# A macaron block in float32: weights split into two fp32r parts against weights used whole as the stationary operand

## The chip, the cores and the metric

The kernel runs on the 8 cores of one Trainium2 chip (two dies, cores 0 to 3 and 4 to 7). Every core computes 64 of the 512 tokens and reads all the weights; no data passes between cores. The metric is the device time in microseconds of the slowest core. TensorE's clock has two levels, 1.2 and 2.4 GHz; the profile gives the granted clock as a share of 2.4 GHz, and some stretches of some cores show 0.81.

## The reference

```python
def swiglu(h, w_gate, w_up, w_down):
    return (jax.nn.silu(h @ w_gate) * (h @ w_up)) @ w_down

x = x + 0.5 * swiglu(rmsnorm(x, ffn1_norm), ffn1_w_gate, ffn1_w_up, ffn1_w_down)
p = rmsnorm(x, mix_norm) @ w_in                  # [u | v | z], 512 columns each
u, v = gelu(u), per_head_rmsnorm(gelu(v))
y_a = u * (einsum('hts,bnshd->bnthd', tril(w_s), v) + b_s)     # chunks of 128 tokens
y_b = (causal mean over the last 2/4/8/16 tokens of z - z) @ w_pool[g] * scale
x = x + concat(y_a, y_b) @ w_out
x = x + 0.5 * swiglu(rmsnorm(x, ffn2_norm), ffn2_w_gate, ffn2_w_up, ffn2_w_down)
out = rmsnorm(x, final_norm)
```

All arrays are float32. d_model is 1024, d_ff 2816, SEQ 512, one layer. The weights lie in memory as 76 grains of 128 x 2048 float32 values (1.049 MB each): 33 for the first FFN, 10 for the mixer, 33 for the second FFN.

## The kernel before

A core takes 128 tokens through the first FFN and the mixer's input (its own 64 and the 64 before them, which the mixer looks back on), and its own 64 through the rest. Tokens lie on the partitions of the activations.

**The stream.** SyncE's queue loads grain after grain in the order of `STREAM` into a ring of `RAW` = 7 buffers `w_raw`. 56 grains come as one DMA each (L271), 20 in four pieces of 256 KB (L274). The load of grain n waits until DVE has split grain n - 7.

**The split.** ScalarE (`split_hi`, L474) copies a grain to `w_hi` in fp32r; VectorE (`split_lo`, L655) writes the rest, raw minus hi, to `w_lo`, also fp32r. The activations are split in the same way into `xt`, `ht` and `yt`.

**The products.** TensorE holds 128 x 128 blocks of the activations as the stationary operand and streams 512 columns of weights past them. `window_product` (first FFN, v and z) makes three products of each block, hi by hi, hi by lo and lo by hi (L310 to L312). `own_product` (u, out, second FFN) has hi and lo of 64 tokens side by side in one stationary block and makes two (L317, L318).

**The order.** An FFN goes in `CHUNKS` = 11 chunks of 256 hidden columns. `plan_ffn` sets the order of a step: gate and up of chunk c, turning the hidden values of chunk c - 1 (L361 by transposes in the first FFN, L371 by a product with the matrix `dup` in the second), down of chunk c - 2. ScalarE and VectorE have their own hand-written orders with splits between the steps of the activations.

Products with f32 operands that are not split occur in this kernel too: L371, L420, L427 and L444, each 64 columns streamed past a 128 x 128 block. The program has 44 of them at L371 and 4 at L444.

Of the kernel before, what the change touches and what calls it, by code (L numbers as in the profile page):

```python
# [5 lines left out]
F32 = mybir.dt.float32  # L19
F32R = mybir.dt.float32r  # L20
# [4 lines left out]
CORES = 8  # L25
# [13 lines left out]
KD = D_MODEL // P  # L39
BANK = 512  # L40
FF = BANK // 2
CHUNKS = D_FF // FF
FB = FF // P
MB = D_MODEL // P
GRAIN = 2048
RAW = 7
PARTS = 6
HIDDENS = 3
PIECES = 4
FIRST = 12  # L50
ENDING = 6

MIXER_LOADS = 20


GU_BANK, DOWN_BANK, TURN_BANK, XT_BANK = (0, 1), (2, 3), (4, 5), (6, 7, 4, 5)
V_BANK, Z_BANK, U_BANK, DIFF_BANK, POOLED_BANK, UT_BANK, SPATIAL_BANK = 0, 1, 4, 5, 6, 7, 0
DUP_BANK = 7


GAIN_FFN, GAIN_MIX, GAIN_V, POOL_SCALE, N_COLS = (0, KD), 2 * KD, 3 * KD, 3 * KD + 4, 3 * KD + 8


def plan_ffn(f):


    order = []
    for step in range(CHUNKS + 2):
        if step < CHUNKS:
            order.append(("gate_up", step))  # L70
        if 1 <= step <= CHUNKS:
            order.append(("turn", step - 1))
        if step >= 2:
            order.append(("down", step - 2))
    if f == 1:

        last_turn = ("turn", CHUNKS - 1)
        order.remove(last_turn)
        order.insert(order.index(("turn", CHUNKS - 2)) + 1, last_turn)
    return order  # L80


FFN = [plan_ffn(f) for f in range(2)]


def plan_stream():

    order = []
    for f in range(2):
        for what, c in FFN[f]:  # L90
            if what == "gate_up":
                order += [(what, f, c, 0), (what, f, c, 1)]
            if what == "down":
                order.append((what, f, c))
        if f == 0:
            order += [(name, half) for name in "vzu" for half in range(2)]
            order += [("out", g) for g in (2, 3, 0, 1)]
    return order
# [5 lines left out]
AT = {what: n for n, what in enumerate(STREAM)}  # L104


PIECED = set(range(FIRST)) | {AT["gate_up", 1, 0, h] for h in range(2)} | set(range(N_GRAINS - ENDING, N_GRAINS))


def build_block(nc: bass.Bass, x_win, stream, columns, pool_band, pool_w, spatial_w, spatial_bias, final_gain, out):  # L110
    with ExitStack() as ctx:
# [12 lines left out]
        x_res = sb("x_res", [P, D_MODEL])  # L124
        x_own = sb("x_own", [OWN, D_MODEL])


        xt = sb("xt", [P, KD, 2 * P], F32R)
        ht = sb("ht", [P, HIDDENS, FB, 2 * P], F32R)

        yt = sb("yt", [P, KD, 2 * OWN], F32R)
        HI, LO = slice(0, P), slice(P, 2 * P)
        OWN_HI, OWN_LO, OWN_BOTH = slice(0, OWN), slice(OWN, 2 * OWN), slice(0, 2 * OWN)

        silu = sb("silu", [P, 2, FF])
        hidden = sb("hidden", [P, 2, FF])
        scaled = sb("scaled", [P, 2, BANK])
        square = sb("square", [P, D_MODEL])
        v_gelu = sb("v_gelu", [P, A_WIDTH])

        sums = sb("sums", [P, 5])
        means = sb("means", [P, 4])
        r = sb("r", [P, 4])
        r_dup = sb("r_dup", [P, 2])
# [3 lines left out]
        minus_half = sb("minus_half", [P, A_HEADS])  # L148
        warm = sb("warm", [P, 3])

        cols = sb("cols", [P, N_COLS])

        ones = sb("ones", [P, P])
        ident = sb("ident", [P, P])
        dup = sb("dup", [P, 2, OWN])
        band = sb("band", [P, GROUPS * OWN])
# [3 lines left out]
        gain_bc = sb("gain_bc", [OWN, D_MODEL])  # L160


        z_mix = square[:, A_WIDTH:]
        diff_t, u_gelu = silu[:, 0, :], silu[:, 1, :]
        spatial, y_a = hidden[:, 0, :], hidden[:, 1, :]
        pooled = scaled[:, 1, 0:GROUPS * OWN]
# [4 lines left out]
        ones_set = sem("ones_set")  # L171
        ident_set = sem("ident_set")
        dup_set = sem("dup_set")
        cols_loaded = sem("cols_loaded")
        band_loaded = sem("band_loaded")
# [3 lines left out]
        final_gain_loaded = sem("final_gain_loaded")  # L179
        w_loaded = [sem(f"w_loaded{s}") for s in range(RAW)]  # L180
        piece_loaded = {(n, i): sem(f"piece_loaded{n}_{i}") for n in PIECED for i in range(PIECES)}
        whi_ready = sem("whi_ready")
        wlo_ready = sem("wlo_ready")
        w_used = sem("w_used")
        half_set = sem("half_set")
        masked = sem("masked")
        xt_turned = sem("xt_turned")
        xhi_ready = sem("xhi_ready")
        xlo_ready = sem("xlo_ready")
        squared = sem("squared")  # L190
        half_mean_ready = sem("half_mean_ready")
        mean_ready = sem("mean_ready")
        r_ready = sem("r_ready")
        dup_done = sem("dup_done")
        rdup_ready = sem("rdup_ready")
        scaled_ready = sem("scaled_ready")
        silu_ready = sem("silu_ready")
        hidden_ready = sem("hidden_ready")
        turned = sem("turned")
        hhi_ready = sem("hhi_ready")  # L200
        hlo_ready = sem("hlo_ready")
        bank_done = sem("bank_done")
        lo_added = sem("lo_added")
# [7 lines left out]
        own_hi_ready = sem("own_hi_ready")  # L211
        own_lo_ready = sem("own_lo_ready")
        zmix_ready = sem("zmix_ready")
        diff_done = sem("diff_done")
        diff_ready = sem("diff_ready")
        pooled_done = sem("pooled_done")
        pooled_ready = sem("pooled_ready")
        uscaled_ready = sem("uscaled_ready")
        ut_done = sem("ut_done")
        ugelu_ready = sem("ugelu_ready")  # L220
        spatial_done = sem("spatial_done")
        spatial_step = sem("spatial_step")
        ya_ready = sem("ya_ready")
        yhi_ready = sem("yhi_ready")
        ylo_ready = sem("ylo_ready")
        gained_ready = sem("gained_ready")
        out_ready = [sem(f"out_ready{b}") for b in range(2)]
        out_stored = sem("out_stored")

        def whole(f, c):  # L230

            return CHUNKS * f + c

        def gu_used(f, c):

            return AT["gate_up", f, c, 1] + 1

        def turned_x(k, tokens):

            return ps[:, XT_BANK[k // 2], (k % 2) * tokens:(k % 2 + 1) * tokens]  # L240

        def loaded(n):

            return w_loaded[n % RAW], 16 * sum(m % RAW == n % RAW and m not in PIECED for m in range(n + 1))

        def raw(n, cut=slice(0, GRAIN)):
            return w_raw[:, n % RAW, cut]

        def hi_part(n, cut=slice(0, GRAIN)):
            return w_hi[:, n % PARTS, cut]  # L250

        def lo_part(n, cut=slice(0, GRAIN)):
            return w_lo[:, n % PARTS, cut]

        def splits(n, i=PIECES - 1):

            return sum(PIECES if m in PIECED else 1 for m in range(n)) + (i + 1 if n in PIECED else 1)

        def piece(i):
            return slice(i * BANK, (i + 1) * BANK)  # L260

        block = ctx.enter_context(nc.Block())

        @block.sync
        def _(sp):
            def load(n, pieces=range(PIECES)):
                if n >= RAW:

                    sp.wait_ge(wlo_ready, splits(n - RAW))
                if n not in PIECED:  # L270
                    sp.dma_start(raw(n), stream[n]).then_inc(w_loaded[n % RAW], 16)  # L271
                    return
                for i in pieces:
                    sp.dma_start(raw(n, piece(i)), stream[n, :, piece(i)]).then_inc(piece_loaded[n, i], 16)  # L274

            half = D_MODEL // 2
            sp.dma_start(x_res[:, 0:half], x_win[:, 0:half]).then_inc(x_loaded[0], 16)
            sp.dma_start(cols[:, :], columns).then_inc(cols_loaded, 16)
            load(0, range(1))
            sp.dma_start(x_res[:, half:], x_win[:, half:]).then_inc(x_loaded[1], 16)  # L280
# [3 lines left out]

            sp.dma_start(band[:, :], pool_band).then_inc(band_loaded, 16)
# [6 lines left out]
            sp.dma_start(gain_bc[:, :], final_gain.to_broadcast([OWN, D_MODEL])).then_inc(final_gain_loaded, 16)  # L292
            for n in range(MIXER_LOADS, N_GRAINS):
                load(n)
            for b in range(2):
                sp.wait_ge(out_ready[b], 1)
            sp.dma_start(out, x_own[:, :]).then_inc(out_stored, 16)
            sp.wait_ge(out_stored, 16)

        @block.tensor  # L300
        def _(pe):
            def parts(n, i):

                cut = slice(i * BANK, (i + 1) * BANK)
                return hi_part(n, cut), lo_part(n, cut)

            def window_product(bank, stat, n, i, first, last):

                hi, lo = parts(n, i)
                nc.tensor.matmul(ps[:, bank, :], stat[:, HI], hi, start=first, stop=False)  # L310
                nc.tensor.matmul(ps[:, bank, :], stat[:, HI], lo, start=False, stop=False)  # L311
                return nc.tensor.matmul(ps[:, bank, :], stat[:, LO], hi, start=False, stop=last)  # L312

            def own_product(bank, stat, n, i, first, last):

                hi, lo = parts(n, i)
                nc.tensor.matmul(ps[:, bank, :], stat, hi, start=first, stop=False)  # L317
                return nc.tensor.matmul(ps[:, bank, :], stat, lo, start=False, stop=last)  # L318
# [638 lines left out]
```

## Time and profile before

| | us |
|---|---|
| three runs | 274.11, 274.32, 276.07 |
| median | 274.32 |
| span of the profiled execution, slowest core (core 1) | 272.8 |
| spans of the eight cores | 265.3 to 272.8 |
| TensorE busy in it | 219.2 |
| VectorE busy | 208.9 |
| ScalarE busy | 190.6 |
| weights and inputs read | 81.28 MB |

The time is the device's and holds a little more than the span, which goes from the first instruction to the last. The time of the profiled execution by itself is not among the numbers; the three runs lie 1.3 to 3.3 us above its span, the median 1.5 us.

### The profile page before, as it was taken

Reading aid. Unit: us, or ns where it says so; the run is one execution under the profiler, and the core shown is the slowest. Engines: PE = TensorE matmul, PEld = TensorE weight load, DVE = VectorE, ACT = ScalarE, POOL = GpSimd, SP = SyncE. Lnnn points to the kernel's source line nnn. Section 1 sums busy time; section 2 is a strip of 40 time slices with the busy share of each in tenths; the row PEclk is TensorE's granted clock in tenths of the full one; section 3 lists DMA queues with packets and bytes.
Section 4 is the critical chain, followed back from the end, with each engine's and each line's share of the span. In section 5 each row is a group of like instructions: output and inputs, shape, how many; then the busy total and the mean of one; then the engine's idle time right before and its main releaser. Section 6 shows DMA issues by size and latency. Waiting matters only on the chain.

```text
span 272.8 us, 2750 instructions; the slowest of 8 cores (265.3 to 272.8 us)
## 1 busy us (share of the span) xinstructions
PE 219.2 (80%) x934; PEld 168.6 (62%) x934; DVE 208.9 (77%) x233; ACT 190.6 (70%) x241; POOL 14.1 (5%) x15
## 2 busy tenths in 40 slices
PE   1498887676999599999689876877999967799780
PEld 1376654465787478867468654666777746578660
DVE  1566777647875777888796879989999788886883
ACT  3575866566563757577794868997888686787742
POOL 1000000000004000000006200210000000000000
PEclk9999999886899889999999999799999999979886
DMA  5999999999999999999999998799999999999801
GB/s 66 300 286 256 275 325 309 344 332 347 318 291 371 335 328 344 341 346 341 344 346 305 279 394 309 264 310 300 325 345 364 329 357 342 285 297 300 262 32 38
DMA packets 20781, 81.72 MB, mean 299 GB/s; under 512 B 2464, under 2 KB 2720, under 8 KB 13600
## 3 DMA queue, kind: packets, MB, share of 16 engines
q1 hardware_dynamic: 20768, 81.55, 92.4%
q8 instruction: 7, 0.11, 0.2%
q14 instruction: 6, 0.05, 0.1%
HBM read 81.28 MB, written 0.26 MB: 299 GB/s over the span
## 4 chain that ended last, share of the span: by engine, by line
issue 34%; DMA 32%; DVE 15%; SPq 8%; ACT 6%; PE 3%; POOL 1%; POOLq 0%; ACTq 0%; DVEq 0%
DMA w_raw<-in_stream 32%; DVE w_lo L655 11%; SPq L274 8%; ACT w_hi L474 4%; DVE xt L658 1%; PE ps L310 1%; PE ps L312 1%; PE ps L311 1%; POOL r L866 1%; DVE square L658 1%; DVE x_own L658 1%; ACT L498 0%; ACT xt L474 0%; ACT x_own L474 0%; DVE v_gelu L652 0%
## 5 line engine op out<-in xcount | busy, mean ns | idle before, releaser
L655 DVE TENSOR_TENSOR w_lo<-w_raw,w_hi 128x512 fp32r<-128x512 f32 (+1 forms) x136 | 179.3, 1348 | 42.2 <-ACT w_hi L474 41.5
L474 ACT ACTIVATE w_hi<-w_raw 128x512 fp32r<-128x512 f32 (+1 forms) x136 | 155.0, 1160 | 55.4 <-DMA w_raw<-in_stream 53.2
L310 PE MATMUL ps<-w_hi,xt 128*128 128x512 f32 x104 | 45.0, 433 | 12.4 <-DVE w_lo L655 10.9
L311 PE MATMUL ps<-w_lo,xt 128*128 128x512 f32 x104 | 43.3, 416 | 0.0
L312 PE MATMUL ps<-w_hi,xt 128*128 128x512 f32 x104 | 43.2, 415 | 0.0
L317 PE MATMUL ps<-w_hi,xt 128*128 128x512 f32 x88 | 35.9, 408 | 0.4 <-DVE w_lo L655 0.4
L318 PE MATMUL ps<-w_lo,xt 128*128 128x512 f32 x88 | 35.4, 402 | 0.0
L310 PEld LDWEIGHTS ps<-w_hi,xt 128*128 128x128 f32 x104 | 21.1, 203 | 23.0 <-DVE w_lo L655 12.7
L312 PEld LDWEIGHTS ps<-w_hi,xt 128*128 128x128 f32 x104 | 21.1, 203 | 4.9
L310 PE MATMUL ps<-w_hi,ht 128*128 128x512 f32 x44 | 19.4, 440 | 5.3 <-DVE w_lo L655 4.9
L311 PEld LDWEIGHTS ps<-w_lo,xt 128*128 128x128 f32 x104 | 21.2, 204 | 3.8
L317 PE MATMUL ps<-w_hi,ht 128*128 128x512 f32 x44 | 19.7, 447 | 3.7 <-DVE ht L655 3.7
L317 PEld LDWEIGHTS ps<-w_hi,xt 128*128 128x128 f32 x88 | 17.5, 198 | 4.7 <-DVE w_lo L655 0.8
L318 PEld LDWEIGHTS ps<-w_lo,xt 128*128 128x128 f32 x88 | 17.2, 196 | 3.6
L371 PE MATMUL ps<-dup,scaled 128*128 128x64 f32 x88 | 12.3, 284 | 8.1 <-ACT scaled L474 8.1
L318 PE MATMUL ps<-w_lo,ht 128*128 128x512 f32 x44 | 18.7, 426 | 0.0
L371 PEld LDWEIGHTS ps<-dup,scaled 128*128 128x128 f32 x88 | 11.2, 196 | 11.5 <-ACT scaled L474 11.2
L312 PE MATMUL ps<-w_hi,ht 128*128 128x512 f32 x44 | 18.2, 414 | 0.0
L311 PE MATMUL ps<-w_lo,ht 128*128 128x512 f32 x44 | 18.1, 412 | 0.0
L866 POOL TENSOR_TENSOR r<-means,minus_half 128x1 f32<-128x1 f32 (+1 forms) x4 | 8.4, 2088 | 185.7 <-DVE means L685 96.0
L310 PEld LDWEIGHTS ps<-w_hi,ht 128*128 128x128 f32 x44 | 8.8, 199 | 9.1 <-issue 4.9
L317 PEld LDWEIGHTS ps<-w_hi,ht 128*128 128x128 f32 x44 | 9.1, 207 | 6.5 <-DVE ht L655 4.8
(79 smaller groups left out, 165.5 us busy)
## 6 DMA issues: line engine op xcount, KB each, us to landing
w_raw<-in_stream SPq DMA_DIRECT2D x56, 1024.0 KB, 16.3
w_raw<-in_stream SPq DMA_DIRECT2D x80, 256.0 KB, 13.5
x_res<-in_x SPq DMA_DIRECT2D x2, 256.0 KB, 5.4
w_pool<-in_pool SPq DMA_DIRECT2D x1, 256.0 KB, 18.5
w_spatial<-in_spatial SPq DMA_DIRECT2D x1, 256.0 KB, 18.6
gain_bc<-in_gain SPq DMA_DIRECT2D x1, 256.0 KB, 18.2
out_own<-x_own SPq DMA_DIRECT2D x1, 256.0 KB, 2.9
band<-in_band SPq DMA_DIRECT2D x1, 128.0 KB, 18.4
```

What stands on the lines that cost most here:

```text
L274: sp.dma_start(raw(n, piece(i)), stream[n, :, piece(i)]).then_inc(piece_loaded[n, i], 16)
L310: nc.tensor.matmul(ps[:, bank, :], stat[:, HI], hi, start=first, stop=False)
L311: nc.tensor.matmul(ps[:, bank, :], stat[:, HI], lo, start=False, stop=False)
L312: return nc.tensor.matmul(ps[:, bank, :], stat[:, LO], hi, start=False, stop=last)
L317: nc.tensor.matmul(ps[:, bank, :], stat, hi, start=first, stop=False)
L318: return nc.tensor.matmul(ps[:, bank, :], stat, lo, start=False, stop=last)
L371: last = nc.tensor.matmul(ps[:, TURN_BANK[c % 2], j * OWN:(j + 1) * OWN], scaled[:, c % 2, j * P:(j + 1) * P], dup[:, 0, :], start=True, s ...
L474: return nc.scalar.activation(dst, src, ACT.Copy, scale=scale)
L655: return nc.vector.tensor_tensor(dst, a, hi.bitcast(F32), ALU.subtract)
L658: return nc.vector.scalar_tensor_tensor(out=dst, in0=a, scalar=scalar, in1=b, op0=op0, op1=op1)
L866: nc.gpsimd.tensor_tensor(r[0:rows, norm:norm + 1], means[0:rows, norm:norm + 1], minus_half[0:rows, 0:1], ALU.pow).then_inc(r_ready, 1)
```

## The change

No weight is split. A 128 x 128 block of a grain, as it was loaded, is the stationary operand, and the activations, features on the partitions and tokens along the free axis, stream past it: 128 columns in the first FFN, 80 for z, 64 for u, out and the second FFN. Only v streams weights (512 columns) past an activation block. Each FFN is two passes: 22 grains with the gate and the up block column of 128 hidden values each (16 products a grain), then 11 grains of down, output block by output block. The ring has 19 buffers, freed by TensorE's last product of a grain. The sum of squares of a norm is made by TensorE with one streamed column (`norm_sum`), spread over the partitions by a product with a diagonal (`spread`), and applied after the product. The pooling is done by additions of VectorE. Grains 0 and 75 come in four pieces, all others as one DMA. The output leaves in two DMAs.

```diff
-        w_raw = sb("w_raw", [P, RAW, GRAIN])
-        w_hi = sb("w_hi", [P, PARTS, GRAIN], F32R)
-        w_lo = sb("w_lo", [P, PARTS, GRAIN], F32R)
+        w_raw = sb("w_raw", [P, RING, GRAIN])
...
             def load(n, pieces=range(PIECES)):
-                if n >= RAW:
-                    sp.wait_ge(wlo_ready, splits(n - RAW))
+                if n >= RING:
+                    sp.wait_ge(w_used, n - RING + 1)
...
+            def norm_sum(norm, k):
+                tokens = TOKENS[norm]
+                pe.wait_ge(squared, KD * norm + k + 1)
+                last = nc.tensor.matmul(ps[0:tokens, SUM_BANK, 0:1], square[:, k, 0:tokens], ones[:, 0:1],
+                                        start=k == 0, stop=k == KD - 1)
...
+            def gate_up(f, b):
+                g, tokens = b // 2, P if f == 0 else OWN
+                if b % 2 == 0 and g >= 2:
+                    pe.wait_ge(hidden_ready, chunks(f, g - 2) + 1)
+                n = AT["gate_up", f, b]
+                for side in range(2):
+                    cut = slice((2 * side + b % 2) * tokens, (2 * side + b % 2 + 1) * tokens)
+                    for k in range(KD):
+                        arrived(n, KD * side + k)
+                        if b == 0 and side == 0:
+                            pe.wait_ge(xm_ready, 2 * KD * f + k + 1)
+                        last = nc.tensor.matmul(ps[:, GU_BANK[g % 2], cut], block_of(n, KD * side + k),
+                                                xm[:, k, 0:tokens], start=k == 0, stop=k == KD - 1)
+                last.then_inc(w_used, 1)
...
+            def down(f, j):
+                tokens = P if f == 0 else OWN
+                if j >= 2:
+                    pe.wait_ge(down_read, KD * f + j - 1)
+                for b in range(FB):
...
+                    last = nc.tensor.matmul(ps[:, DOWN_BANK[j % 2], 0:tokens], block_of(n, i % BLOCKS),
+                                            hidden[:, b, 0:tokens], start=b == 0, stop=b == FB - 1)
```

TensorE's order at the start of the first FFN, before (`xt` holds the turned activations, `w_hi` and `w_lo` the split weights; the name after the comma is the stationary operand):

```order
1 L329 MATMUL ps<-ident,x_res 128x128 [waits x_loaded0,ident_set]
2 L329 MATMUL ps<-ident,x_res 128x128 [waits x_loaded0] x3
3 L329 MATMUL ps<-ident,x_res 128x128 [waits x_loaded1] x4
4 L310 MATMUL ps<-w_hi,xt 128x512 [waits xlo_ready,wlo_ready]
5 L311 MATMUL ps<-w_lo,xt 128x512
6 L312 MATMUL ps<-w_hi,xt 128x512
```

and with the change (`xm` is x times the norm's gain, `square` its squares):

```order
1 L269 MATMUL ps<-xm,w_raw 128x128 [waits xm_ready,piece_loaded0_0,ones_set]
2 L269 MATMUL ps<-xm,w_raw 128x128 [waits xm_ready] x3
3 L269 MATMUL ps<-xm,w_raw 128x128 [waits xm_ready,piece_loaded0_1]
4 L269 MATMUL ps<-xm,w_raw 128x128 [waits xm_ready] x3
5 L269 MATMUL ps<-xm,w_raw 128x128 [waits piece_loaded0_2]
6 L269 MATMUL ps<-xm,w_raw 128x128 x3
7 L269 MATMUL ps<-xm,w_raw 128x128 [waits piece_loaded0_3]
8 L269 MATMUL ps<-xm,w_raw 128x128 x3
9 L246 MATMUL ps<-ones,square 128x1 [waits squared] x8
10 L269 MATMUL ps<-xm,w_raw 128x128 [waits w_loaded1]
```

The transposes and the waits for splits are gone; TensorE waits for the loads themselves, and eight one-column products stand behind the first grain.

TensorE's order from the last products of the mixer into the second FFN, before:

```order
509 L317 MATMUL ps<-w_hi,yt 128x512
510 L318 MATMUL ps<-w_lo,yt 128x512
511 L331 MATMUL ps<-ident,x_own 128x64 x8
512 L317 MATMUL ps<-w_hi,xt 128x512
513 L318 MATMUL ps<-w_lo,xt 128x512
```

and with the change (`y_t` is the mixer's output, L269 gate and up, L255 the spread of the norm's factor):

```order
24 L298 MATMUL ps<-xm,w_raw 128x80 x32
25 L298 MATMUL ps<-xm,w_raw 128x64 x32
26 L346 MATMUL ps<-hidden,w_pool 128x64 x4
27 L354 MATMUL ps<-w_spatial,hidden 64x64 x8
28 L312 MATMUL ps<-y_t,w_raw 128x64 x64
29 L269 MATMUL ps<-xm,w_raw 128x64 x16
30 L246 MATMUL ps<-ones,square 64x1 x8
31 L269 MATMUL ps<-xm,w_raw 128x64 x16
32 L255 MATMUL ps<-diag,ones 128x64
33 L269 MATMUL ps<-xm,w_raw 128x64 x320
```

Streams of 512 columns have given way to products of 64, with the eight one-column products 16 products after the start of the second FFN.

## Rows read from the trace of the kernel before

**Rows 1.** The page's busy times and slices.
```profile
PE 219.2 (80%) x934; PEld 168.6 (62%) x934; DVE 208.9 (77%) x233; ACT 190.6 (70%) x241; POOL 14.1 (5%) x15
...
DMA  5999999999999999999999998799999999999801
```

**Rows 2.** The page's costliest groups.
```profile
L655 DVE TENSOR_TENSOR w_lo<-w_raw,w_hi 128x512 fp32r<-128x512 f32 (+1 forms) x136 | 179.3, 1348 | 42.2 <-ACT w_hi L474 41.5
L474 ACT ACTIVATE w_hi<-w_raw 128x512 fp32r<-128x512 f32 (+1 forms) x136 | 155.0, 1160 | 55.4 <-DMA w_raw<-in_stream 53.2
...
L371 PE MATMUL ps<-dup,scaled 128*128 128x64 f32 x88 | 12.3, 284 | 8.1 <-ACT scaled L474 8.1
...
L371 PEld LDWEIGHTS ps<-dup,scaled 128*128 128x128 f32 x88 | 11.2, 196 | 11.5 <-ACT scaled L474 11.2
```

**Rows 3.** Core 1 in stages: us, busy time of each engine, clock, DMA share, GB/s.
```profile
0.00:16.00 16.00, 6.77 (x19) 4.92 (x20) 6.37 (x15) 7.83 (x18) 1.32 (x9) 1.00 0.79 187
16.00:120.00 104.00, 89.85 (x356) 68.59 (x355) 74.41 (x78) 67.62 (x81) 3.33 (x2) 0.93 1.00 323
```

**Rows 4.** What SyncE's queue waited for on core 1.
```profile
SPq L271 <- DVE w_lo L655: 145.0, 53, 7.3
```

**Rows 5.** Core 1's timeline, eight f32 weight loads: start, length, engine.
```profile
156.97 0.97 PEld L444 LDWEIGHTS ps<-dup,scaled 128*128 128x128 f32 x8
```

**Rows 6.** Core 2's timeline, the same products.
```profile
157.41 1.15 PEld L444 LDWEIGHTS ps<-dup,scaled 128*128 128x128 f32 x8
```

**Rows 7.** Core 1's timeline, in the first 16 us.
```profile
8.83 0.63 ACT L474 ACTIVATE w_hi<-w_raw 128x512 fp32r<-128x512 f32 x1 [2.44 <-DMA w_raw<-in_stream]
...
14.16 0.63 PE L310 MATMUL ps<-w_hi,xt 128*128 128x512 f32 x1
...
14.59 0.63 PE L311 MATMUL ps<-w_lo,xt 128*128 128x512 f32 x1
```

**Rows 8.** Core 1's timeline, TensorE on 512 columns from 18.69 us.
```profile
18.69 0.40 PE L312 MATMUL ps<-w_hi,xt 128*128 128x512 f32 x1
...
21.87 0.39 PE L311 MATMUL ps<-w_lo,xt 128*128 128x512 f32 x1
```

**Rows 9.** Spans and mean clocks.
```profile
core 2: 271.5 us, clock 0.879
core 3: 268.7 us, clock 0.869
```

**Rows 10.** Core 0 in stages (columns as in rows 3).
```profile
153.30:156.70 3.40, 2.25 (x30) 1.98 (x29) 3.25 (x5) 0.85 (x3) 0.00 (x0) 1.00 1.03 347
156.70:160.10 3.40, 3.08 (x7) 2.48 (x8) 2.02 (x4) 2.84 (x4) 0.00 (x0) 0.50 1.03 345
160.10:163.50 3.40, 3.40 (x16) 2.76 (x15) 3.40 (x3) 3.40 (x6) 0.00 (x0) 1.00 1.01 306
```

**Rows 11.** Core 1 in stages, between the mixer and the second FFN.
```profile
168.70:172.10 3.40, 0.93 (x9) 0.73 (x9) 3.28 (x8) 1.81 (x7) 0.00 (x0) 1.00 1.02 292
```

**Rows 12.** Core 2 in stages.
```profile
120.00:145.00 25.00, 21.32 (x91) 16.23 (x91) 21.53 (x26) 20.02 (x24) 2.11 (x1) 0.97 0.98 339
...
182.00:262.00 80.00, 76.53 (x322) 63.55 (x321) 70.09 (x69) 63.25 (x77) 0.00 (x0) 0.80 0.94 312
...
254.00:257.40 3.40, 3.33 (x22) 3.00 (x20) 2.99 (x6) 3.31 (x7) 0.00 (x0) 0.81 0.81 312
257.40:260.80 3.40, 3.40 (x15) 2.87 (x14) 3.40 (x9) 3.35 (x10) 0.00 (x0) 0.81 0.14 55
```

**Rows 13.** Core 1's groups, shapes apart: busy time, mean ns.
```profile
L866 POOL TENSOR_TENSOR r<-means,minus_half 128x1 f32<-128x1 f32 x2 | 5.3, 2642 | 71.7 <-DVE means L685 71.7
...
L652 DVE TENSOR_TENSOR hidden<-hidden,silu 128x256 f32<-128x256 f32 x1 | 0.4, 426 | 1.4 <-ACT silu L603 1.4
```

**Rows 14.** Core 1's timeline, the end.
```profile
264.73 0.39 PE L318 MATMUL ps<-w_lo,ht 128*128 128x512 f32 x1
```

More of the change, by code:

```diff
@@ L89, in plan_stream @@
     for f in range(2):
[L90 to L94, printed above, removed]
+        order += [("gate_up", f, b) for b in range(FB)]
+        order += [("down", f, i) for i in range(KD * FB // BLOCKS)]
         if f == 0:
             order += [(name, half) for name in "vzu" for half in range(2)]
-            order += [("out", g) for g in (2, 3, 0, 1)]
+            order += [("out", half, i) for half in "ba" for i in range(2)]
     return order
@@ L222, in build_block, with used, down_finished, block_of @@
         spatial_step = sem("spatial_step")
+        yb_ready = sem("yb_ready")
         ya_ready = sem("ya_ready")
-        yhi_ready = sem("yhi_ready")
-        ylo_ready = sem("ylo_ready")
+        out_a_done = sem("out_a_done")
+        part_ready = sem("part_ready")
+        x2_ready = sem("x2_ready")
         gained_ready = sem("gained_ready")
[L227 to L257, printed above, removed]
+        out_ready = [sem(f"out_ready{h}") for h in range(2)]
+        out_stored = [sem(f"out_stored{h}") for h in range(2)]
+        def used(*what):
+            return w_used, AT[what] + 1
+        def down_finished(f, j):
+            if j == KD - 1:
+                return used("down", f, KD * FB // BLOCKS - 1)
+            return down_done, (KD - 1) * f + j + 1
+        def block_of(n, i):
+            return w_raw[:, n % RING, i * P:(i + 1) * P]
         def piece(i):
             return slice(i * BANK, (i + 1) * BANK)
+        def chunks(f, g):
+            return CHUNKS * f + g
+        half = KD // 2
         block = ctx.enter_context(nc.Block())
@@ L300, in _ @@
+            for h in range(2):
+                sp.wait_ge(out_stored[h], 16)
         @block.tensor
         def _(pe):
[L302 to L312, printed above, removed]
@@ new lines, in _ @@
+            pe.wait_ge(ones_set, 1)
+            for b in range(FB):
+                gate_up(0, b)
+                if b == 0:
+                    for k in range(KD):
+                        norm_sum(0, k)
+                if b == 1:
+                    spread(0)
+            for j in range(KD):
+                down(0, j)
+                if j >= 1:
+                    norm_sum(1, j - 1)
+            for k in range(KD):
+                n, i = AT["v", k // 4], k % 4
+                arrived(n, 4 * i)
+                pe.wait_ge(xm_ready, KD + k + 1)
+                last = nc.tensor.matmul(ps[:, V_BANK, :], xm[:, k, :], w_raw[:, n % RING, piece(i)],
+                                        start=k == 0, stop=k == KD - 1)
+                if i == 3:
+                    last.then_inc(w_used, 1)
+                if k == 3:
+                    norm_sum(1, KD - 1)
@@ new lines, in _ @@
+            spread(1)
+            by_channel("z", Z_BANK, P - ZT)
+            by_channel("u", U_BANK, P - OWN)
+            pe.wait_ge(pool_loaded, 16)
+            pe.wait_ge(diff_ready, 1)
+            for g in range(GROUPS):
+                last = nc.tensor.matmul(ps[:, POOLED_BANK, g * OWN:(g + 1) * OWN], w_pool[:, g * P:(g + 1) * P],
+                                        diff[:, g, :], start=True, stop=True)
+            last.then_inc(pooled_done, 1)
+            pe.wait_ge(masked, 1)
@@ new lines, in _ @@
+            pe.wait_ge(vnorm_ready, 1)
+            for q in range(PAIRS):
+                for e in range(2):
+                    head = 2 * q + e
+                    last = nc.tensor.matmul(
+                        ps[e * HEAD_DIM:(e + 1) * HEAD_DIM, SPATIAL_BANK, q * OWN:(q + 1) * OWN],
+                        v_gelu[:, head * HEAD_DIM:(head + 1) * HEAD_DIM],
+                        w_spatial[:, head * OWN:(head + 1) * OWN], start=True, stop=True)
+            last.then_inc(spatial_done, 1)
@@ new lines, in _ @@
+            pe.wait_ge(yb_ready, 1)
+            out_half("b", range(4, KD), (OUT_B_BANK,))
+            pe.wait_ge(ya_ready, 1)
+            out_half("a", range(0, 4), OUT_A_BANK)
+            for b in range(FB):
+                gate_up(1, b)
+                if b == 0:
+                    for k in range(KD):
+                        norm_sum(2, k)
+                if b == 1:
+                    spread(2)
+            for j in range(KD):
+                down(1, j)
+                if j >= 1:
+                    norm_sum(3, j - 1)
@@ L471, in _ @@
+            norm_sum(3, KD - 1)
+            spread(3)
         @block.scalar
         def _(act):
[L473 to L484 removed]
@@ L582, in _ @@
-            act.wait_ge(w_used, AT["v", 1] + 1)
+            for h in range(2):
+                act.wait_ge(x_loaded[h], 16)
+                cut = slice(h * half, (h + 1) * half)
+                squares(square[:, cut, :], x_win[:, cut, :], half)
+            for g in range(CHUNKS):
+                silu_of(0, g)
+            for j in range(KD):
+                act.wait_ge(xnew_ready, j + 1)
+                squares(square[:, j, :], x_win[:, j, :], 1)
+            warm_up(1, ACT.Gelu_apprx_tanh)
@@ L649, in _ @@
+            warm_up(2, ACT.Silu)
+            for h in range(2):
+                act.wait_ge(x2_ready, h + 1)
+                cut = slice(h * half, (h + 1) * half)
+                squares(square[:, cut, 0:OWN], x_own[:, cut, :], half)
+            for g in range(CHUNKS):
+                silu_of(1, g)
+            for j in range(KD):
+                act.wait_ge(xnew_ready, KD + j + 1)
+                squares(square[:, j, 0:OWN], x_own[:, j, :], 1)
         @block.vector
@@ new lines, in _ @@
+            dve.wait_ge(cols_loaded, 16)
+            for k in range(KD):
+                dve.wait_ge(x_loaded[k // half], 16)
+                scale(xm[:, k, :], x_win[:, k, :], cols[:, GAIN_FFN[0] + k:GAIN_FFN[0] + k + 1]).then_inc(xm_ready, 1)
+            mean(0)
+            dve.wait_ge(ident_set, 1)
+            diagonal(0)
+            widen(0)
+            for g in range(CHUNKS):
+                scale_gate(0, g)
+                make_hidden(0, g)
+            for j in range(KD):
+                residual(0, j, x_win)
+                scale(xm[:, j, :], x_win[:, j, :], cols[:, GAIN_MIX + j:GAIN_MIX + j + 1]).then_inc(xm_ready, 1)
@@ new lines, in _ @@
+            dve.wait_ge(*used("z", 1))
+            multiply(z[:, :, :], ps[:, Z_BANK, 0:GROUPS * ZT].rearrange("p (g t) -> p g t", t=ZT),
+                     blocks(r_wide[:, 1, P - ZT:], GROUPS)).then_inc(z_step, 1)
+            before, step = z, 1
+            for g, after in enumerate((s_a, s_b, s_a, s_b)):
+                reach = 2 * step - 1
+                dve.wait_ge(z_step, g + 1)
+                add(after[:, g:, reach:], before[:, g:, reach:], before[:, g:, reach - step:ZT - step]).then_inc(
+                    z_step, 1)
+                before, step = after, 2 * step
@@ new lines, in _ @@
+            for h in range(2):
+                cut = slice(h * half, (h + 1) * half)
+                dve.wait_ge(*used("out", "a", h))
+                add(x_own[:, cut, :], x_part[:, cut, :],
+                    ps[:, OUT_A_BANK[h], 0:half * OWN].rearrange("p (k t) -> p k t", t=OWN)).then_inc(x2_ready, 1)
+                dve.wait_ge(x2_ready, h + 1)
+                multiply(xm[:, cut, 0:OWN], x_own[:, cut, :],
+                         column(GAIN_FFN[1] + h * half, half, OWN)).then_inc(xm_ready, half)
@@ new lines, in _ @@
+            mean(2)
+            diagonal(2)
+            widen(2)
+            for g in range(CHUNKS):
+                scale_gate(1, g)
+                make_hidden(1, g)
+            for j in range(KD):
+                residual(1, j, x_own)
+                scale(x_part[:, j, :], x_own[:, j, :],
+                      cols[:, GAIN_FINAL + j:GAIN_FINAL + j + 1]).then_inc(gained_ready, 1)
+            mean(3)
+            diagonal(3)
+            dve.wait_ge(gained_ready, KD)
+            dve.wait_ge(spread_done, 4)
@@ L860, in _, with root @@
+            for h in range(2):
+                cut = slice(h * half, (h + 1) * half)
+                multiply(x_gained[:, cut, :], x_part[:, cut, :],
+                         blocks(ps[:, SPREAD_BANK, 0:OWN], half)).then_inc(out_ready[h], 1)
         @block.gpsimd
         def _(pool):
-            nc.gpsimd.memset(minus_half[:, :], -0.5).then_inc(half_set, 1)
-            def root(norm, rows):
+            def root(norm):
+                rows = TOKENS[norm]
                 pool.wait_ge(mean_ready, norm + 1)
```

783 lines of the change are left out of this document (230 added, 553 removed).

## The prediction

> **What bounds the kernel now.** First the page's busy times and slices [rows 1]: no engine is full (TensorE 80%, VectorE 77%, ScalarE 70%), but the DMA engines stand at nine tenths or more in nearly every slice. Then the costliest groups [rows 2]: VectorE's split takes 179.3 us and waits for ScalarE's, and ScalarE's waits 53.2 us for the stream. The stage table [rows 3] gives the stream's rate while it runs: 323 GB/s with a DMA share of 1.00 from 16 to 120 us, so a grain (1.049 MB) takes 3.25 us, and 76 grains 247 us. SyncE's queue does wait for the split of the buffer that it wants [rows 4], 145 us in 53 waits, but the transfers that it has queued keep the engines busy meanwhile. So the kernel is bound by its stream, with the splits close behind. To be faster, the new kernel must keep TensorE under 3.25 us a grain, 203 ns for each of a grain's 16 products.
>
> **The price of an unsplit product.** L371 has 88 records for 44 products of the program [rows 2]: one f32 product is two weight loads and two matmul records. Eight records of L444, four products, show their pitch: the loads take 0.97 us from the first start to the last end [rows 5]; less the 0.20 of one load [rows 2] that is 0.77 over 7, 110 ns a record, and I take 112. So a product costs 0.224 us, and its pitch is that of the loads, at 64 columns. On core 2, whose granted clock is 0.81 there, it is (1.15 - 0.22)/7 = 133 ns a record, I take 134, and 0.267 us a product [rows 6]. At 1.2 GHz no row has a whole run of them; 512-column matmuls are 0.43 us apart there [rows 7] and 0.227 at 2.4 GHz [rows 8], next to the 0.224 of an f32 product, so I take 0.427 us a product, 213 ns a record.
>
> At 128 columns the trace has no f32 product that multiplies. From below it costs what the loads do, 0.224. From above, if matmul and load did not overlap, a record would add the time that its columns need: 14 matmuls of 512 columns lie between 18.69 and 21.87 us [rows 8], 227 ns each, and four passes over 128 columns are as much, which makes 0.224 + 0.227 = 0.45. At 64 columns the overlap is complete [rows 5], so I take the longer of the two, 0.227. The Trainium skill, "FP8 and Floating Point Precision", section TensorE Precision Notes, says that true FP32 takes 4 passes through the array; the two records a product of L371, 112 ns each, agree with two passes a record, and by one pass a record the sum would not change, since the loads alone hold the pitch.
>
> Either price is above 203 ns. TensorE becomes the bound and the stream waits for it, behind 19 buffers.
>
> **The sum, with the clock at 2.4 GHz as far as it holds.** The first piece of weights lands at 8.8 us [rows 7]; x is asked for ahead of it, and VectorE's multiplications lie in that time: first product at 8.9. The engine starts at 1.2 GHz as before (pitch 0.43 at 14 us, 0.23 from 18.7 [rows 7, 8]); it has no splits to wait for now, so I take the rise at 15 us. Grain 0 then ends at 15.4. Eight `norm_sum` products, 16 records at 0.112, to 17.2. The other 512 products of the first FFN: 116.0, to 133.2; seven more sums (1.6), one spread (0.2) and a first 25 us in which the stream barely feeds 3.6 us a grain (1.0): 136.0. v: 0.6 of waiting for VectorE's residual, 8 products of 512 columns in four passes (8 x 0.907 = 7.3), a sum and a spread (0.4): 144.3. GpSimd's power (2.6 us [rows 13]) is hidden behind v's second half (3.6 us); were it not, it would cost up to 1. z and u: 64 x 0.224 = 14.3, to 158.6; VectorE's pooling, some nine steps of at most 0.43 [rows 13], is done under u. Pooled and spatial products and a wait for y_b: 1.7, to 160.3. out: 64 x 0.224 = 14.3, to 174.6. Then 0.25 for the residual, 16 products (3.6), eight sums (1.0, 64-column loads): 179.5.
>
> ScalarE and VectorE have at most two or three operations of 0.43 us for 7.2 us of TensorE; their cover is never thin. The splits (334 us of busy time [rows 2]) were beside the stream and give back nothing of their own.
>
> **The step that decides: the second FFN's clock.** It has 528 products of 64 columns. What does the clock do under them? Core 0, 153.3 to 156.7 us: TensorE is busy 2.25 of 3.40 us with 30 records, mostly short f32 ones, and the granted clock falls to 0.50 in the next stretch [rows 10]. Core 1 is busy 0.93 of 3.40 us between mixer and second FFN [rows 11]; it too falls there. Core 0 comes back after seven records of 512 columns that fill 3.08 of 3.40 us at 1.2 GHz [rows 10]. No row shows the clock coming back under 64-column products, and in the second FFN there is nothing else. An f32 product of 64 columns keeps the array streaming for about half of the load's time; 16 records of one column stream nothing for 1 us. So I forecast that the clock falls to 1.2 GHz behind these eight sums, at about 181 us on the slowest of eight cores, and that it never rises again. The remaining 505 products at 0.427: 215.6; sums and spread there 2.0: 398.8. The tail was 7.7 us from the last matmul's end at 265.1 to the span's end [rows 14], and the chain (residual, square, sum, power, diagonal, spread, multiply, DMA) is about as long: 7.3. Span 406. The median lies 1.5 us above the span of the profiled execution: 407.6.
>
> **The 0.81.** Cores 2 and 3 had it before [rows 9], core 2 from within the stretch 120 to 145 us and at 0.80 from 182 to 262 [rows 12]. It cost nothing then; now it does. If one core has it from about 140 us, some 144 products until the fall of the clock take 0.043 more each, and v's last ones: 7.3. I take that in: 415. The Trainium skill, "TensorE: Matmul & The Clock Gate", has a peak-current limiter that takes a whole die to 13/16 soon after a third core starts dense matmuls. The trace agrees in the value on core 2, and not in extent: core 1 of the same die stays at 1.00. By the page the first FFN would be slow from its start, which is the second rival.
>
> **Forecast and rivals.**
> 1. As summed: TensorE-bound, clock lost behind the sums, 0.81 late or absent: 407 to 418. Chance 0.45.
> 2. Clock at 0.81 through the first FFN too: 1056 records at 22 ns more, 23 us: 430 to 440. For it: the first FFN now streams without the pauses that it had (89.85 of 104 us busy [rows 3]); against: core 2 came to it only within the stretch from 120 us [rows 12]. Chance 0.2.
> 3. The clock falls already in the mixer, at the wait for y_b (160 us), where 64-column products have begun: out costs 64 x 0.203 = 13 more and the first 16 products 3: 424 to 435, and 450 with rival 2. Chance 0.15.
> 4. The clock holds at 2.4 GHz: 512 x 0.224 = 114.7 and 0.6 in place of 219: 304, and 333 where 0.81 holds. For it: core 2 had 22 records, many of them short, from 254.0 to 257.4 us and kept its clock [rows 12]; wide matmuls lay between. Chance 0.12.
> 5. The clock never rises in the first FFN either: 107 more, 520. The start shows it rising under 512-column matmuls alone. Chance 0.05.
> 6. The other side: an f32 product with a weight block costs under 203 ns (one record's pitch, say, where the next block's load hides the second). Then the stream binds: 2.6 + 247 us, the last grain's products and the tail: about 262. Against it are the two records of L371 on every core. Chance 0.03.
>
> Cases 1 to 3 hold 0.8; with the unknowns (late rise, power not hidden, a later fall that would take off up to 20) their range is 385 to 455. A measurement of this kernel can tell about 1% from no change; faster 0.03, within 1% 0.01, slower 0.96.
>
> **What would show it.** In the profile of the changed kernel: two records a product, 111 to 116 ns apart in the first FFN (mean distance of grains 3.6 us); DMA share well under 1.00 once the ring is full; SyncE's queue waiting for TensorE; the granted clock 1.00 or 0.81 until about 180 us and 0.50 to the end; records 213 ns apart there. The forecast is wrong if the clock stays up under 64-column products (rival 4), or if records in the first FFN are more than 120 ns apart at a clock of 1.00, which would add 8 us or more.

## The result: 1.48 times the time before

The changed kernel takes 407.96 us in the median of six runs (405.2 to 429.0), the kernel before 275.97 beside it; the ratio is 1.482 (95% interval 1.467 to 1.497). The ratio is taken over the runs that count as fast, three of the six here (405.21, 407.88 and 408.04); the profiled execution (405.31) counts as slow because two cores of one die kept their clock, which leaves the slowest core's time as it is. The forecast was 415, in a range of 385 to 455.

The page of the changed kernel, core 0, answers to [rows 1]: TensorE is now at 96%, ScalarE and VectorE are nearly idle, and the line of the clock breaks in two.

```profile
span 403.6 us, 5363 instructions; the slowest of 8 cores (299.3 to 403.6 us)
## 1 busy us (share of the span) xinstructions
PE 388.3 (96%) x2480; PEld 382.5 (95%) x2480; DVE 42.2 (10%) x134; ACT 20.8 (5%) x51; POOL 5.2 (1%) x13
...
PEclk9999999999999999985555555555555555555555
DMA  6999999999999999999999653530000000000000
```

The eight cores do not agree. Six end at about 402 us with a mean clock of 0.72, two at about 300 with 0.99:

```profile
core 0: 403.6 us, clock 0.722
...
core 4: 299.8 us, clock 0.993
core 5: 401.8 us, clock 0.719
core 6: 299.3 us, clock 0.992
core 7: 402.3 us, clock 0.721
```

This is not one die against the other, and the cores that escape are others in the other runs (core 7; core 5; 2 and 7; 1 and 3; 2 and 7). Counting the run of 429.0, ten of 48 core executions escaped. In that run core 6 took 427.3 us with a mean clock of 0.668, and core 7 took 324.6 with 0.901: both about 25 us above their like. By its time core 7 kept its clock in the second FFN, and the low mean clocks suggest that both stood at 1.2 GHz longer than the others before it. No trace holds that execution, so this is not shown and its cause stays open.

Core 0 and core 4 run the same program alike until the second FFN. First core 0's stages (us, busy time of PE, PEld, DVE, ACT, POOL, clock, DMA share, GB/s), which answer to [rows 3]:

```profile
15.70:137.00 121.30, 121.30 (x1072) 119.86 (x1071) 17.04 (x49) 8.55 (x21) 1.23 (x2) 1.00 1.00 336
...
179.50:403.60 224.10, 218.99 (x1024) 217.49 (x1022) 13.43 (x51) 5.45 (x19) 0.54 (x1) 0.50 0.30 104
```

and core 4's last:

```profile
179.50:299.80 120.30, 115.33 (x1020) 114.27 (x1018) 13.41 (x51) 5.46 (x19) 0.54 (x1) 0.98 0.53 193
```

The same thousand records fill 219 us at 0.50 and 115 at a mean of 0.98 (core 4's clock is lower only in its last 10 us, where TensorE runs out of work). That is the whole difference of 104 us. Core 0's groups with shapes apart say it by record. The mean length of a 64-column record of L269 is 410 ns here and 275 on core 4; a record overlaps the next, so its length is more than its distance from the next:

```profile
L269 PE MATMUL ps<-xm,w_raw 128*128 128x64 f32 x704 | 145.5, 410 | 0.2 <-DVE xm L429 0.2
L269 PE MATMUL ps<-xm,w_raw 128*128 128x128 f32 x704 | 82.0, 281 | 10.1 <-DMA w_raw<-in_stream 10.1
```

Core 0's timeline at the turn into the second FFN. The clock falls at 179.5 us, 2.5 us after the last sum. On the other five cores that lost it, it falls between 176.2 and 179.5 us, 1.6 to 2.6 us after their own last sum:

```profile
157.56 14.51 PE L312 MATMUL ps<-y_t,w_raw 128*128 128x64 f32 x128
...
173.11 2.89 PE L269 MATMUL ps<-xm,w_raw 128*128 128x64 f32 x24 [0.15 <-DVE xm L429]
175.94 1.09 PE L246 MATMUL ps<-ones,square 128*64 128x1 f32 x16
176.96 4.78 PE L269 MATMUL ps<-xm,w_raw 128*128 128x64 f32 x32
```

TensorE was not idle in the 3.40 us ahead of the fall; it was busy for all of them. Core 0 again, in stages:

```profile
176.10:179.50 3.40, 3.40 (x39) 3.38 (x38) 0.40 (x2) 0.00 (x0) 0.54 (x1) 1.00 1.01 359
```

SyncE's queue waits for TensorE now where it waited for VectorE's split [rows 4]; its largest item on the stream is

```profile
SPq L204 <- PE ps L269: 106.7, 21, 8.7
```

### The profile page after: what moved, and what is told of

Same layout as the page of the kernel before. It is cut to its first block, busy times and chain, and to the rows that moved or that the text cites. A ratio compares the mean times of both kernels' runs of the same rounds, so it can differ in the third digit from the quotient of the medians.

```text
span 403.6 us, 5363 instructions; the slowest of 8 cores (299.3 to 403.6 us)
## 1 busy us (share of the span) xinstructions
PE 388.3 (96%) x2480; PEld 382.5 (95%) x2480; DVE 42.2 (10%) x134; ACT 20.8 (5%) x51; POOL 5.2 (1%) x13
## 4 chain that ended last, share of the span: by engine, by line
issue 55%; PE 41%; DMA 2%; DVE 0%; SPq 0%; POOLq 0%; POOL 0%; DVEq 0%
PE ps L269 21%; PE ps L283 10%; PE ps L312 4%; PE ps L298 4%; DMA w_raw<-in_stream 2%; PE ps L334 2%; PE ps L246 1%; PE ps L255 0%; PE ps L346 0%; PE ps L354 0%; POOLq L66 0%; POOL r L593 0%; DVE xm L429 0%; DVE x_own L432 0%; DVE x_gained L429 0%
## 5 line engine op out<-in xcount | busy, mean ns | idle before, releaser
L269 PE MATMUL ps<-xm,w_raw 128*128 128x128 f32 (+1 forms) x1408 | 227.5, 345 | 10.2 <-DMA w_raw<-in_stream 10.1
L269 PEld LDWEIGHTS ps<-xm,w_raw 128*128 128x128 f32 x1408 | 226.4, 259 | 10.6 <-issue 10.0
L283 PE MATMUL ps<-hidden,w_raw 128*128 128x128 f32 (+1 forms) x704 | 117.7, 349 | 0.0
L283 PEld LDWEIGHTS ps<-hidden,w_raw 128*128 128x128 f32 x704 | 115.5, 262 | 0.1
L429 DVE TENSOR_TENSOR gate<-ps,r_wide 128x256 f32<-128x256 f32 (+1 forms) x22 | 7.9, 358 | 184.8 <-PE ps L269 184.6
L392 ACT ACTIVATE silu<-gate 128x256 f32<-128x256 f32 (+1 forms) x22 | 8.0, 363 | 221.4 <-DVE gate L429 221.4
L312 PE MATMUL ps<-y_t,w_raw 128*128 128x64 f32 x128 | 14.5, 275 | 0.0
L312 PEld LDWEIGHTS ps<-y_t,w_raw 128*128 128x128 f32 x128 | 14.4, 192 | 0.1
L298 PE MATMUL ps<-xm,w_raw 128*128 128x80 f32 (+1 forms) x128 | 14.4, 275 | 0.0
L298 PEld LDWEIGHTS ps<-xm,w_raw 128*128 128x128 f32 x128 | 14.4, 192 | 0.0
L246 PE MATMUL ps<-ones,square 128*128 128x1 f32 (+1 forms) x64 | 8.2, 227 | 0.6 <-ACT square L385 0.6
L255 PEld LDWEIGHTS ps<-diag,ones 128*128 128x128 f32 (+1 forms) x8 | 1.7, 250 | 1.8 <-DVE diag L435 1.2
## 6 DMA issues: line engine op xcount, KB each, us to landing
w_raw<-in_stream SPq DMA_DIRECT2D x74, 1024.0 KB, 33.1
```

What stands on the lines that cost most here:

```text
L246: last = nc.tensor.matmul(ps[0:tokens, SUM_BANK, 0:1], square[:, k, 0:tokens], ones[:, 0:1], start=k == 0, stop=k == KD - 1)
L269: last = nc.tensor.matmul(ps[:, GU_BANK[g % 2], cut], block_of(n, KD * side + k), xm[:, k, 0:tokens], start=k == 0, stop=k == KD - 1)
L283: last = nc.tensor.matmul(ps[:, DOWN_BANK[j % 2], 0:tokens], block_of(n, i % BLOCKS), hidden[:, b, 0:tokens], start=b == 0, stop=b == FB - 1)
L298: last = nc.tensor.matmul(ps[:, bank, c * tokens:(c + 1) * tokens], block_of(n, i % BLOCKS), xm[:, k, lo:], start=k == 0, stop=k == KD - 1)
L312: last = nc.tensor.matmul(ps[:, banks[j // per_bank], cut], block_of(n, i % BLOCKS), y_t[:, k, :], start=at_k == 0, stop=at_k == len(ks) - 1)
L392: nc.scalar.activation(silu[:, g % 2, 0:2 * tokens], gate[:, g % 2, 0:2 * tokens], ACT.Silu).then_inc(silu_ready, 1)
```

## The experiments

Each starts from the changed kernel and is named by its label. Its times stand beside runs of the kernel before on the same chip (275.9 to 276.5 us).

**e1_sums_spread.** The sums between the products.

```diff
+                        if f == 1 and b == 1 and k % 2 == 1:
+                            norm_sum(2, 4 * side + k // 2)
...
-                if b == 0:
-                    for k in range(KD):
-                        norm_sum(2, k)
-                if b == 1:
+                if b == 2:
                     spread(2)
```

> Same products; the eight one-column sums of the second FFN's norm stand singly between the products of its second grain, not in a row behind the first, and the spread one grain later. Theory A (the row of sums, which streams nothing for 1 us among 64-column products, takes the clock to 1.2 GHz, and 64-column products never bring it back): nearly all cores keep 2.4 GHz to the end, slowest core 298 to 306 us. Rival B (the pause and the turn from out to the second FFN take the clock, or 64-column products alone lose it sooner or later): six of eight cores fall as before, 403 to 408 us, or at scattered times.

Measured: 407.4 us (ratio 1.477, 1.474 to 1.480), and all eight cores fell (clock 0.718 to 0.721, spans 403.5 to 406.1). Theory A as I had put it, that the row of sums is what matters, is wrong, and the time lies in rival B's range. On each core the fall comes after the first of the spread sums, between 176.1 and 179.1 us. The timeline of core 2 shows what the edit did instead:

```profile
176.35 0.28 PE L246 MATMUL ps<-ones,square 128*64 128x1 f32 x2
176.56 0.66 PE L269 MATMUL ps<-xm,w_raw 128*128 128x64 f32 x4
177.15 0.28 PE L246 MATMUL ps<-ones,square 128*64 128x1 f32 x2
177.35 0.66 PE L269 MATMUL ps<-xm,w_raw 128*128 128x64 f32 x4
177.94 0.28 PE L246 MATMUL ps<-ones,square 128*64 128x1 f32 x2
```

A sum and two products take 0.79 us. Two products alone take 0.45, so a sum placed singly costs 0.35 us, where one in a row costs 0.12 (in core 0's row above, 1.09 us less 0.20 for the last record is 15 steps of 59 ns, and a sum has two records). Spreading drew the sums out from 1 us to some 6, and cost time instead of saving the clock. By itself this run does not exclude rival B; the next does.

**e2_sums_64_columns.** Same place, same eight sums, 64 columns streamed.

```diff
+                n = OWN if norm == 2 else 1
-                last = nc.tensor.matmul(ps[0:tokens, SUM_BANK, 0:1], square[:, k, 0:tokens], ones[:, 0:1],
+                last = nc.tensor.matmul(ps[0:tokens, SUM_BANK, 0:n], square[:, k, 0:tokens], ones[:, 0:n],
```

> The same eight sums at the same place, each streaming 64 columns of ones instead of one (64 equal columns are written, one is used). The load of a 64-column block holds about as long, so the sums cost 1.0 to 1.2 us as before. Theory A: nothing streams nothing any more, the clock stays at 2.4 GHz, slowest core 298 to 306 us. Rival B (place and pause at the turn): 403 to 408 us with six of eight cores fallen.

Measured: 302.15 us (ratio 1.096, 1.094 to 1.099). No core fell:

```profile
core 0: 300.0 us, clock 0.992
...
core 3: 297.3 us, clock 0.997
...
core 7: 300.2 us, clock 0.992
```

Core 7's timeline shows that the order, the pause before it and nearly the length of the sums are as they were:

```profile
172.89 2.89 PE L270 MATMUL ps<-xm,w_raw 128*128 128x64 f32 x24
175.71 1.15 PE L247 MATMUL ps<-ones,square 128*64 128x64 f32 x16
176.79 3.79 PE L270 MATMUL ps<-xm,w_raw 128*128 128x64 f32 x32
```

An edit that adds work takes 106 us away. Rival B, pause and place, is refuted: both stayed. And the 64-column products of the second FFN held the clock from 176.8 us until TensorE ran out of work, on every core. The sums of the last norm still stream one column in this kernel; seven of them stand singly, 22 products apart, and did not take the clock. Of the 132 us that the change costs, the fall of the clock is thus 106; the other 26 (302.15 against 275.92) are the price of the products themselves.

**e3_second_ffn_128_columns.** The sums as in the changed kernel, the second FFN's products twice as wide.

```diff
-                g, tokens = b // 2, P if f == 0 else OWN
+                g, tokens = b // 2, P
...
-                tokens = P if f == 0 else OWN
+                tokens = P
                 if j >= 2:
```

> Gate, up and down products of the second FFN stream 128 columns, 64 of them left over from before and not used. The price of a product is its two weight loads, so at the same clock nothing changes: 112 ns a record. Theory A: with 128 columns the row of sums does not take the clock, or it comes back; 298 to 306 us on all cores. If the columns set the price: 112 ns would become more, up to 224, and the time would be 300 to 420 us at 2.4 GHz.

Measured: 301.98 us (ratio 1.096, 1.093 to 1.099), all eight cores at 0.995 to 0.998. It equals e2 within 0.1%, with twice the columns in 528 products. Core 7's group beside it; L269 holds all 1408 records of both FFNs:

```profile
L269 PE MATMUL ps<-xm,w_raw 128*128 128x128 f32 x1408 | 162.0, 278 | 9.4 <-DMA w_raw<-in_stream 8.6 <-DVE xm L435 0.7
```

So an f32 product of 64 or of 128 columns is priced by its two weight loads at 2.4 GHz, and the unused columns are free. The clock did not fall here on any core until the last 10 us, though the same eight one-column sums stand in the same place.

**e4_first_ffn_64_columns.** The first FFN's products half as wide. Its output is not the reference's: half of the window's tokens go without the first FFN.

```diff
-                g, tokens = b // 2, P if f == 0 else OWN
+                g, tokens = b // 2, OWN
+                lo = P - OWN if f == 0 else 0
...
-                                                xm[:, k, 0:tokens], start=k == 0, stop=k == KD - 1)
+                                                xm[:, k, lo:lo + tokens], start=k == 0, stop=k == KD - 1)
```

> Gate, up and down products of the first FFN stream 64 columns: the other 64 tokens of the window are left out of the first FFN. Theory A (64-column products do not bring the clock up): the first FFN runs at 1.2 GHz throughout, 213 ns a record, some 107 us more, and the clock comes up only under v's 512 columns: 505 to 515 us. Rival C (any unbroken work brings it up, and the second FFN's loss had another cause): the first FFN takes its 120 us and the whole 403 to 408 us. If the clock came up at the same point as in the changed kernel, a record would still take 112 ns.

Measured: 516.9 us in one run. On core 0:

```profile
10.00:242.00 232.00, 232.00 (x1086) 231.48 (x1086) 13.40 (x51) 6.39 (x21) 1.22 (x2) 1.00 0.69 230
242.00:245.60 3.60, 3.60 (x6) 1.53 (x5) 0.00 (x0) 1.16 (x2) 0.00 (x0) 1.00 0.79 280
245.60:286.50 40.90, 40.75 (x349) 37.76 (x348) 9.68 (x25) 4.05 (x7) 2.48 (x3) 1.00 0.84 257
286.50:514.00 227.50, 222.66 (x1041) 221.16 (x1040) 13.66 (x52) 5.45 (x19) 0.80 (x2) 0.50 0.20 66
...
99.78 3.62 PE L270 MATMUL ps<-xm,w_raw 128*128 128x64 f32 x16
```

The last row is from its timeline. The first two rows print a clock of 1.00, but that is a trap: the column says 1.00 until the trace holds its first event of the clock, on this core at 245.6 us. The records tell the truth: 1086 of them in 232 us, 214 ns each, which is the 1.2 GHz price (16 in a row: (3.62 - 0.42)/15 = 213). TensorE was busy without a pause for 232 us and the clock did not come up. It came up under v's 512 columns, held through 41 us of mostly 64- and 80-column products, and fell in the second FFN. Core 6 came up as late and kept its clock then: 408.4 us. So theory A's second half stands, on seven cores of this one run; that core 6 kept its clock after its sums is the same kind of escape as above.

**e6_sums_four_times and e7_four_times_128_columns.** The same longer row of sums, once before 64-column and once before 128-column products.

```diff
+                    pe.wait_ge(squared, KD * 2 + KD)
+                    for again in range(3):
+                        for k in range(KD):
+                            nc.tensor.matmul(ps[0:OWN, SUM_BANK, 0:1], square[:, k, 0:OWN], ones[:, 0:1],
+                                             start=k == 0, stop=k == KD - 1)
```

> The eight sums of the second FFN's norm are made four times over (32 one-column products, 3.7 us in place of 0.9), 64-column products as in the changed kernel. Theory A: all eight cores lose the clock there, none stays at 2.4 GHz; slowest core 405 to 411 us, fastest above 400.

Measured: 413.2 us in one run; all eight cores fell (0.716 to 0.719), the fastest core took 407.6. The time is 2 us over the upper end that was expected; core 0 alone, at 411.5, stands out from the others' 407.6 to 408.8.

> The same four-fold sums, with 128 columns streamed by the second FFN's products (64 of them unused). Theory A: all cores lose the clock at the sums, but 128-column products bring it back within 4 to 8 us, as 512-column ones did; each core ends at 305 to 312 us. Rival D (the clock comes back only under wide matmuls, or not at all in this phase): 403 to 411 us.

Measured: 308.4 us in one run, spans 304.2 to 306.7. Core 0 in stages:

```profile
173.00:176.70 3.70, 3.70 (x56) 3.58 (x54) 0.00 (x0) 0.00 (x0) 0.00 (x0) 1.00 1.00 348
176.70:180.10 3.40, 3.40 (x27) 3.38 (x27) 0.40 (x2) 0.00 (x0) 0.54 (x1) 0.50 0.98 335
180.10:183.50 3.40, 3.40 (x17) 3.40 (x17) 0.00 (x0) 0.00 (x0) 0.00 (x0) 0.50 1.01 323
183.50:186.90 3.40, 3.40 (x30) 3.21 (x29) 0.81 (x3) 0.31 (x1) 0.00 (x0) 1.00 1.03 354
```

Every core fell, and every core came back, core 5 after 3.4 us and the other seven after 6.8. The pair is the cleanest test of the forecast's main step. Before products of 128 columns the sums cost 6.4 us over e3: some 2.8 are the added sums (24 at 0.12), and the other 3.6 are about half of the 6.8 us at half the clock. Before products of 64 columns the fall lasts to the end of the kernel.

**e9_ten_products_a_grain.** e3 with 384 of 1056 products of the FFNs left out, so that its output is not the reference's.

```diff
+                        if k in (4, 5, 6):
+                            continue
...
+                    if 4 <= i % BLOCKS < 10 and 0 < b < FB - 1:
+                        continue
```

> The kernel with 128 columns in the second FFN, with 6 of 16 products of most grains of both FFNs left out (672 of 1056 remain), so that its output is not the reference's. The stream, the ring and everything else stay. A grain costs TensorE 2.3 us. By the theory that the stream would bind below 203 ns a product of 16 to the grain (3.25 us a grain): 255 to 265 us, TensorE waiting for transfers. Rival E (TensorE's products alone set the time, the stream has much room): 384 products less at 0.224 us, 86 us less than with all of them, 216 us.

Measured: 262.3 us (ratio 0.951, 0.945 to 0.957 against the kernel before). The page of it:

```profile
PE 213.7 (82%) x1712; PEld 198.9 (76%) x1712; DVE 42.1 (16%) x134; ACT 20.8 (8%) x51; POOL 5.2 (2%) x13
...
DMA  4999999999999999999999999999999999999911
```

and what TensorE waited for on the same core (us in all, times, longest):

```profile
PE ps L271 <- DMA w_raw<-in_stream: 32.0, 30, 9.7
```

The DMA engines are full from end to end. It is 39.7 us under e3, not 86: the stream takes over at about 262 us. While the stream stays as it is, this is the most that cheaper products could bring to this design, and no run here that computes the reference came under the kernel before.

## Why the prediction was right, and where it was not

**The bound.** The forecast put TensorE in the stream's place, because an f32 product at 0.224 us is above the stream's 203 ns. Shown: TensorE is busy all of 121.30 us, and e9 shows the stream's floor at 262, the figure of the sixth rival. One sign that was named did not come: the DMA share was to be well under 1.00 once the ring was full. It stood at 1.00 with 336 GB/s all through the first FFN, and in the page's slices it drops only from about 222 us on, 43 us after the clock had fallen. SyncE's queue did wait for TensorE before that, but what it had issued kept the engines full (a grain landed 33.1 us after its issue, in the median). At 336 GB/s a grain takes 3.12 us where TensorE needs 3.55: the bound had passed to TensorE all the same.

**The price of a product.** Taken as 0.224 us at 64 columns and 0.227 at 128. Core 0 has eleven 128-column records in a row in the first FFN:

```profile
39.83 1.39 PE L269 MATMUL ps<-xm,w_raw 128*128 128x128 f32 x11
```

(1.39 - 0.28)/10 is 111 ns, 0.222 us a product, and e2 and e3 agree within 0.1% over 528 products. The lower bound was the value. At 1.2 GHz 213 ns was taken and 213 measured. For v the sum had 0.907 us a product in four passes:

```profile
134.33 3.68 PE L334 MATMUL ps<-w_raw,xm 128*128 128x512 f32 x8
```

(3.68 - 0.68)/7 is 0.429 a record, two records a product, 0.86. 512 columns at 2.4 GHz in one pass took 0.227 in the kernel before [rows 8], so a record is two passes and a product four. By the Trainium skill, "FP8 and Floating Point Precision", section TensorE Precision Notes, true FP32 takes 4 passes; these rows agree.

**The stages.** By the sum v should have started at 136.6 us, the pooled products at 158.6, out at 160.3, the second FFN at 174.9, and the sums have ended at 179.5. On core 0 they stand at 134.3, 156.0, 157.6, 171.9 and 177.0. Each stage came 2.3 to 3.0 us early. Three terms were high (0.227 for 0.222, 1.0 us for a thin stream that did not bind, v's passes); against them, the first product came at 10.07 instead of 8.9, and the rise of the clock at 15.7 instead of 15.

**The clock's fall.** The step that decided was that the clock falls behind the eight sums, at about 181 us, and that 64-column products never raise it. It fell at 179.5 on core 0. e4 shows the second half by itself, and e6 beside e7 shows it again. e2 shows that the single columns of the sums are the cause, at this place. Where the reasoning was loose: it had the sums' being in a row as the culprit, and e1 shows that they do the same, on all eight cores, when they stand apart. It also leaned on two falls in the kernel before with pauses in them (TensorE busy 2.25 and 0.93 of 3.40 us [rows 10, 11]), where this one came with none. And two of eight cores kept their clock, as in other runs one or two did; why those, no run shows. The forecast for the slowest core did not hang on it.

**The term that was wrong.** 7.3 us were taken in for a granted clock of 0.81. No core of the profiled execution has such a stretch: cores 4 and 6, which never fell before the end, average 0.993 and 0.992, and the other six show 1.00 up to their fall and 0.50 behind it. The sum without the term, 407.6, is close to what came out (407.96), and part of that is luck: its span was 406 where the profiled one was 403.6, since the stages came early and the tail was shorter, and the six runs lie at 405.2 and 405.3, at 407.9 to 408.1, and one at 429.0. By the Trainium skill, "TensorE: Matmul & The Clock Gate", Part 1: The HAM clock gate, a peak-current limiter takes a die to 13/16 once three of its cores run dense matmuls. In the runs that were profiled with all eight cores dense at 2.4 GHz (e2, e3) the mean clocks are 0.991 to 0.998, so it did not act in these runs. The kernel before showed 0.81 on core 2 [rows 12], and core 3 has a mean as low as core 2's [rows 9]. Why there and not here stays open. The measurement decides: rival 2, at a chance of 0.2, did not come.

**The rivals.** The fourth, the clock holding, at 304 us, is what two cores did (spans of 299.8 and 299.3) and what e2 and e3 made of the whole chip (302). It was named as the sign of being wrong, and it held on a quarter of the cores; only the slowest core's time, which is the metric, followed the forecast. The third, an earlier fall, is in no trace; the run of 429.0 has its time, and core 7 in it, which escaped in the second FFN at 324.6, does not look like it. The tail was given 7.3 us; from the end of the last product at 397.1 to the span's end it is 6.5.

## What to carry to other kernels

Price an unsplit f32 product by its two weight loads, 0.222 to 0.224 us for a 128 x 128 block at 2.4 GHz, with 64 columns streamed past it as with 128; with as few as 64 tokens to stream that is twice what the split form costs TensorE here (two matmuls of 0.227 us for 128 x 512 weights, hi and lo, against four products of 0.224). Before putting narrow products in a long phase, look at whether the clock could come back in that phase at all: a fall that cost about 4 us before products of 128 columns (e7) cost 106 before products of 64. Widening a product to columns that nobody needs was free here, at 128 columns under two weight loads, and it was a cheap repair, worth 106 us.

## What the runs showed of the hardware

- TensorE busy for 232 us without a pause on 64-column f32 products stayed at 1.2 GHz (e4). The same products held 2.4 GHz for 115 us, once the clock was up (e2, and core 4 of the changed kernel).
- The clock can fall while TensorE is busy without a pause: 3.40 of 3.40 us ahead of the fall on core 0. Eight sums of one column each took it, and the same eight with 64 columns did not (e2).
- Under f32 products of 128 columns the clock came back after 3.4 us on one core and 6.8 on seven (e7).
- Two identical cores of one die can take 299.8 and 401.8 us for the same program in the same execution.
- A one-column sum past a stationary block of 64 columns costs 0.12 us in a row of its like, and 0.35 singly between products with 128-column blocks (e1).
- The clock's column reads 1.00 until the first clock event of the trace. At the changed kernel's start, and for 245 us in e4, it was 1.2 GHz; the distance of records shows it.
